# Weight units of 1 MB moved as two halves through a ring of nine, in a decoder trunk on eight cores

## The diff under test

Each unit is moved by two transfers of 128 x 1024 (512 KB, rows of 4 KB in place of 8 KB), each with a semaphore of its own. ScalarE, and TensorE for the direct slots, wait for their half alone; a modulation unit waits for both. For a place that held a "w" unit, SyncE issues each half when TensorE has signalled the slot that was in that half.

```diff
-        raw_in = [sem(f"raw_in{k}") for k in range(RAW)]
+        raw_in = [sem(f"raw_in{k}") for k in range(2 * RAW)]
...
-        def raw_arrived(n):
-            return raw_in[n % RAW], 16 * (n // RAW + 1)
+        def raw_arrived(n, half_):
+            return raw_in[2 * (n % RAW) + half_], 16 * (n // RAW + 1)
...
-                if n >= RAW:
-
-                    if STREAM[n - RAW][0] == "w":
-                        sp.wait_ge(*slot_done.at(last_slot_of[n - RAW]))
-                    else:
-                        sp.wait_ge(*ada_used.at(*STREAM[n - RAW][1:]))
+                for k in range(2):
+                    if n >= RAW:
+
+                        if STREAM[n - RAW][0] == "w":
+                            sp.wait_ge(*slot_done.at(first_slot_of[n - RAW] + k))
+                        elif k == 0:
+                            sp.wait_ge(*ada_used.at(*STREAM[n - RAW][1:]))
+                    sp.dma_start(blk(raw, 2 * (n % RAW) + k, SLOT), blk(weights[n, :, :], k, SLOT)).then_inc(raw_in[2 * (n % RAW) + k], 16)
                 if unit[0] == "w":
-                    last_slot_of[n] = slot + 1
+                    first_slot_of[n] = slot
                     slot += 2
-                sp.dma_start(blk(raw, n % RAW, UNIT), weights[n, :, :]).then_inc(raw_in[n % RAW], 16)
...
-                    act.wait_ge(*raw_arrived(UNIT_AT[s]))
+                    act.wait_ge(*raw_arrived(UNIT_AT[s], s % 2))
...
-                pe.wait_ge(*(raw_arrived(UNIT_AT[s]) if direct(s) else lo_done.at(s)))
+                pe.wait_ge(*(raw_arrived(UNIT_AT[s], s % 2) if direct(s) else lo_done.at(s)))
...
-                pe.wait_ge(*raw_arrived(n))
+                for k in range(2):
+                    pe.wait_ge(*raw_arrived(n, k))
```

More of the change, by code:

```diff
@@ L466, in _ @@
             slot = 0
-            last_slot_of = {}
+            first_slot_of = {}
             for n, unit in enumerate(STREAM):
```

## What the kernel has to compute

```python
for l in range(DEPTH):                                   # 2
    ada = (silu(c) @ w_ada[l] + b_ada[l])[:, None, :]    # 1024 -> 6 x 1024
    sh_m, sc_m, gt_m, sh_f, sc_f, gt_f = jnp.split(ada, 6, axis=-1)
    h = rmsnorm(x, g_mix[l]) * (1.0 + sc_m) + sh_m
    z = h @ w_in[l] + b_in[l]                            # 1024 -> 8 x 1024: u, v, p, a, a_gate, 3 gates
    y_a = spatial_gating(u, v, ...) @ w_pa[l]
    y_b = multiscale_pool(p, pool_w[l], ...) @ w_pb[l]
    y_c = conformer_conv(a, a_gate, ...) @ w_pc[l]       # causal, width 31
    merged = gates[:, :, 0] * y_a + gates[:, :, 1] * y_b + gates[:, :, 2] * y_c
    x = x + gt_m * (merged @ w_out[l])
    h = rmsnorm(x, g_ffn[l]) * (1.0 + sc_f) + sh_f
    g_part, u_part = jnp.split(h @ w_ffn_in[l], 2, axis=-1)   # 1024 -> 2 x 2816
    x = x + gt_f * ((silu(g_part) * u_part) @ w_ffn_out[l])
return rmsnorm(x, g_final)
```

## Where the time went without the edit

| | before |
|---|---|
| median of 3 runs | 766.83 us (758.67 to 771.16) |
| profiled execution, time | 758.42 us |
| profiled execution, span of the slowest core | 756.6 us |
| spans of the 8 cores | 745.8 to 756.6 us |
| mean granted TensorE clock | 0.907 to 0.918 |
| TensorE matmul busy | 628.0 us (83%) |
| VectorE busy | 602.4 us (80%) |
| ScalarE busy | 414.6 us (55%) |
| HBM read | 229.03 MB, 303 GB/s over the span |
| share of the weight queue's packets | 92.1% of 16 engines' span |
| chain of waits | PE 42%, DVE 26%, DMA 20%, ACT 5%, issue 5% |

### One profiled run, no edit

The page is one execution under the profiler, slowest core; times in us unless marked ns, Lnnn a source line. Parts: engine busy times, 40 slices in busy tenths (PEclk is TensorE's granted clock), DMA queues, the critical chain, the costliest instruction groups (busy, mean ns, idle before and its releaser), DMA issues.

```text
span 756.6 us, 7876 instructions; the slowest of 8 cores (745.8 to 756.6 us)
## 1 busy us (share of the span) xinstructions
PE 628.0 (83%) x2696; PEld 433.5 (57%) x2696; DVE 602.4 (80%) x1085; ACT 414.6 (55%) x516; POOL 11.3 (1%) x9
## 2 busy tenths in 40 slices
PE   2569998998999588689999499896996899698884
PEld 0157675665777467478877376553553555465562
DVE  4163579999999869799778699997888577888875
ACT  1034435555634577478667374644545295486661
POOL 0002000000000000000000030000000000000000
PEclk9859998999979799989999989998888899799987
DMA  8999999999989788849999999999999899699990
GB/s 246 342 328 335 331 329 333 322 288 322 333 292 304 282 269 276 304 156 300 311 333 333 330 333 323 338 334 334 333 340 335 292 328 330 207 312 341 332 320 16
DMA packets 32248, 229.81 MB, mean 304 GB/s; under 512 B 3600, under 2 KB 3728, under 8 KB 4688
## 3 DMA queue, kind: packets, MB, share of 16 engines
q1 hardware_dynamic: 32208, 229.30, 92.1%
HBM read 229.03 MB, written 0.26 MB: 303 GB/s over the span
## 4 chain that ended last, share of the span: by engine, by line
PE 42%; DVE 26%; DMA 20%; ACT 5%; issue 5%; SPq 1%; DVEq 0%; ACTq 0%
DMA raw<-weights_in 20%; DVE wlo L798 12%; PE psum L1208 8%; PE psum L1209 8%; PE psum L1210 8%; DVE conv L920 6%; PE psum L1200 4%; PE psum L1204 3%; PE psum L1205 3%; PE psum L1262 3%; ACT whi L539 2%; PE psum L1193 2%; PE psum L1372 1%; PE psum L1303 1%; DVE tmp_b L873 1%
## 5 line engine op out<-in xcount | busy, mean ns | idle before, releaser
L798 DVE TENSOR_TENSOR wlo<-raw,whi 128x1024 fp32r<-128x1024 f32 x290 | 347.5, 1232 | 56.8 <-ACT whi L539 55.5
L539 ACT CAST whi<-raw 128x1024 fp32r<-128x1024 f32 x290 | 291.4, 1049 | 175.4 <-DMA raw<-weights_in 142.2
L1208 PE MATMUL psum<-whi,h 128*128 128x512 f32 x280 | 115.2, 411 | 16.5 <-DVE wlo L798 14.4
L920 DVE SCALAR_TENSOR_TENSOR conv<-zc,col,conv 128x128 f32<-128x128 f32 (+1 forms) x480 | 117.9, 314 | 0.1
L1209 PE MATMUL psum<-whi,h 128*128 128x512 f32 x280 | 113.1, 404 | 0.0
L1210 PE MATMUL psum<-wlo,h 128*128 128x512 f32 x280 | 112.7, 402 | 0.0
L1262 PE MATMUL psum<-raw,cact 128*32 128x512 f32 x384 | 61.2, 731 | 24.0 <-DMA raw<-weights_in 24.0
L1208 PEld LDWEIGHTS psum<-whi,h 128*128 128x128 f32 x280 | 55.2, 197 | 32.0 <-issue 13.7
L1210 PEld LDWEIGHTS psum<-wlo,h 128*128 128x128 f32 x280 | 54.9, 196 | 12.2
L1209 PEld LDWEIGHTS psum<-whi,h 128*128 128x128 f32 x280 | 55.3, 197 | 11.5
L1204 PE MATMUL psum<-whi,h 128*128 128x512 f32 x70 | 32.6, 465 | 4.8 <-DVE wlo L798 3.4
(11 more groups left out here) (224 smaller groups left out, 896.8 us busy)
## 6 DMA issues: line engine op xcount, KB each, us to landing
raw<-weights_in SPq DMA_DIRECT2D x212, 1024.0 KB, 16.1
ln_gb<-ln_rows_in SPq DMA_DIRECT2D x2, 1024.0 KB, 22.2
ws_t<-ws_in SPq DMA_DIRECT2D x1, 1024.0 KB, 34.1
fix<-fixed_in SPq DMA_DIRECT2D x1, 704.0 KB, 28.5
x_w<-x_in SPq DMA_DIRECT2D x1, 512.0 KB, 11.4
x_e<-x_in SPq DMA_DIRECT2D x1, 512.0 KB, 13.0
ws_t<-ws_in SPq DMA_DIRECT2D x1, 512.0 KB, 15.3
g_final<-final_in SPq DMA_DIRECT2D x1, 512.0 KB, 13.6
```

What stands on the lines that cost most here:

```text
L539: nc.scalar.copy(hi_slot(s), raw_slot(s)).then_inc(*hi_done.up(s))
L798: V.tensor_tensor(lo_slot(s), raw_slot(s), hi_slot(s).bitcast(f32), ALU.subtract).then_inc(*lo_done.up(s))
L920: i = V.scalar_tensor_tensor(out=a, in0=zs, scalar=w, in1=a, op0=ALU.mult, op1=ALU.add)
L1208: pe.matmul(to, hi, w_hi, start=start, stop=False)
```

## Expected

The prediction took the weight transfers to bound the kernel almost everywhere. Gains of 4 us in dry stretches and 1.06 us at the end summed to about 5 us, against more, smaller-row transfers; it expected 762 us, between 748 and 776 us.

## Timing with the edit

Change in run time: +3.0%.

The change makes the kernel slower: 780.52 us (median of 4 runs, 779.13 to 781.20) against 769.0 us for the kernel before in the same comparison; the ratio is 1.0305, with a 95% interval of 1.0275 to 1.0335. The ratio is larger than that of the two medians because it leaves out the runs of before in which the chip itself was disturbed; it amounts to some 23 us (780.5 less 780.5 / 1.0305).

What follows compares the result with a forecast made beforehand.

Steps and rivals of the forecast that it cites:

- What bounds the kernel: Nearly everywhere the weight transfers limit: 674 us of the 756.6 us span at 330 GB/s, with the queue normally deep.
- ScalarE's waiting for weights: ScalarE's 142.2 us of waiting for arrivals would not vanish; half a unit arriving 1.6 us earlier only shifts the phase.
- The gain in dry stretches: Where the queue runs dry, such as 260 to 300 us: half of 1.6 us, five times, 4 us won.
- the shorter tail: After the last unit lands at 739.40 us, its first half is done earlier, so one 1.06 us cast drops out.
- gain of 5 us: Over the whole kernel, the sum of 4 us from dry stretches and 1.06 us at the end, about 5 us.
- SyncE has time for twice the issues: On SyncE, 212 more issues fit, since nearly all of its span is waiting (265.1 and 216.3 us for products).
- the term for the rate: For the weight queue, 330 GB/s as in an undisturbed stretch such as 440 to 480 us; weights take 674 us.
- a slower queue as the way to a worse end: Queue moves 4 KB rows at 309 GB/s: weights 45 us longer, end about 812 us; chance 0.10 of over 2% slower.

## Afterwards

### Why the prediction was wrong

The main cause of the loss is the place of the halves in DRAM. The change leaves a unit's rows of 8 KB as they were, so each half transfer reads 4 KB of every 8 KB, and transfers with that distance move fewer bytes while the queue is full: 320.9 GB/s in the mean over the eight cores against 332.6 before, in a stretch where the queue is busy all of the time in both kernels. With each half laid in one piece in DRAM, and all else of the change kept, the cores moved 335.6 GB/s there and the kernel took 765.01 us, 0.9988 of before (0.9942 to 1.0034), where the change took 1.0305.

- **What bounds the kernel.** The prediction said that the transfer of the weights does, that SyncE's waits show a full queue, and that half a unit coming earlier gives nothing while the queue is full. That was right, and it is why 3.5% of rate became 3% of time: at the two rates, 222.3 MB take 24.4 us more, and the kernel became slower by 3.05% (2.75% to 3.35%), some 23 us. ScalarE's waiting for weights, 142.2 us before, did not vanish in the change (165.6 us); with each half in one piece it fell to 82.8 us, and the kernel was no faster than before.
- **The gain in dry stretches.** Put at 4 us, half a unit for each of five stretches at half weight, and 1.06 us for the shorter tail, which came to 0.9 us. The queue did fill: the time outside packets fell from 58.2 to 50.5 us in the mean over the cores, and with the hand-back alone put back to whole units it was 61.1 us. But filling it was not time won. The first of the dry stretches was busy 0.95 instead of 0.80 of the time and moved 259 GB/s instead of 252. And the two kernels that keep all of the change but the costly distance show no gain of 5 us, which would be 0.9935 of before: they took 0.9988 (0.9942 to 1.0034) with each half in one piece and 0.9993 (0.9961 to 1.0024) with rows 12 KB apart. In the second, the mean time outside packets was 5.5 us less than before (52.7 us) and the packets took 10.1 us more (704.6 against 694.5 us). So this term was too high as well; whether a smaller gain is left, the runs do not settle.
- **SyncE has time for twice the issues.** It had: it still waited 203.8 and 118.0 us for products to free places, and the layout in one piece, with as many issues, lost nothing. In the change the median issue took 590 ns instead of 328 ns on the slowest core; in one piece it took 328 ns.
- **The step that failed** is the term for the rate, which the sum held at its old value. The prediction did name a slower queue as the way to a worse end, but for rows of 4 KB, and sized it by an early stretch of 309 GB/s, at 45 us. Rows of 4 KB are not the price: the kernel before with rows of 4 KB and no gaps took 1.0075 of before (0.9997 to 1.0154), and the change with its rows 12 KB apart 0.9993 (0.9961 to 1.0024). The term that was missed is the distance between the rows, which the diff shows in its source operand: `blk(weights[n, :, :], k, SLOT)` is a column block of an array whose rows are 8 KB. It measured 24.4 us in the rate, about 3% in time.
- **A theory that fell on the way.** The packet records show a median of 309 ns for 8 KB and 159 ns for 4 KB (the shortest are 307 and 156 ns), so 9 ns more for each further row: 15 us over the span, for 27,136 more rows on 16 engines. That is a good part of the loss in size, and the theory is wrong: the kernels with 4 KB rows and no costly distance have the same median and shortest packets, and their rate in the full stretch is no lower than before. What differs is the mean: on the slowest core a packet of 4 KB took 209 ns in the change against 201 ns with each half in one piece. What holds up the longer packets no run here shows.

The Trainium skill, in "DMA: Bandwidth & Descriptors", section "Latency and other measured facts", lists copies between HBM tensors whose rows lie at large power-of-two distances, with 207 GB/s at 512 KiB and 103 GB/s at 4 MiB, where 4 KiB of padding on the 4 MiB brings back 214 GB/s; it calls its explanation, an aliasing of memory channels, an inference. The runs here agree in kind at distances of 8 and 16 KB (320.9 and 325.4 GB/s against 333.1 at 12 KB), far below those it lists, and for loads into the on-chip memory. The same page of the Trainium skill, section "Measured (HBM→SBUF, 128 partitions, SWDGE, issued from GpSimd)", advises transfers of 1 MiB or more, from transfers that GpSimd issued with one core at work. Here 424 transfers of 512 KB, issued by SyncE into a deep queue, cost nothing measurable once their rows lay well (0.9988).

### What to carry to other kernels

When a transfer is cut into column blocks, its rows in DRAM get a distance that they did not have; lay each transfer's bytes in one piece in DRAM, which the host can do for weights, or measure the rate at that distance, before judging the cut. In a kernel whose queue is full nearly all of the time, read the GB/s of a stretch where the share is 1.00: where the share is full and the GB/s fall, the transfers themselves have become slower. A finer hand-back in front of a full queue bought nothing measurable here, even with the rate restored. A price per packet that comes near the loss in size is no proof; a run that keeps the packets and takes the suspected cause away is.

### What the runs showed of the hardware that was not expected

- Rows of 4 KB at distances of 4 and 12 KB in DRAM moved 335.6 and 333.1 GB/s per core with all eight cores loading, at 8 and 16 KB 320.9 and 325.4 GB/s. At 16 KB the cores differed, 316 to 333 GB/s in the same stretch, and so they did at 8 KB with the hand-back put back to whole units, 318 to 334 GB/s (mean 326.3).
- Transfers of 64 partitions with rows of 8 KB moved 230 GB/s with the queue 99.1% busy, where the same bytes in transfers of 128 partitions moved 304 GB/s over the span at 92.1%; the kernel took 1.3054 of before. No run here shows why.
- SyncE's issues took longer in the change, and twice as many of them is not enough to explain it. On the slowest core the median went from 328 ns (212 issues before) to 590 ns (424 in the change), while the fastest stayed at 327 ns; with 424 issues and each half in one piece in DRAM the median was 328 ns. What sets it no run here shows. The three kernels in this order (issues, then the shortest, median and longest in ns):

```profile
L496 SPq DMA_DIRECT2D raw<-weights_in x212: 327/328/6805, 1.2 to 717.8; - x106
...
L494 SPq DMA_DIRECT2D raw<-weights_in x424: 327/590/5882, 1.2 to 746.4; - x142
...
L494 SPq DMA_DIRECT2D raw<-weights_in x424: 327/328/4377, 1.2 to 726.8; - x142
```
